# Hybrid two-layer decoder trunk: transfers instead of TensorE for 36 norm transposes, eight b_out accumulations issued during layer 1, and layer 1's first keys moved behind six query projections

## The diff under test

In the six tiles that have four blocks and are followed by four (i = 0 to 5), two of the four n0 transposes and all four n1 transposes are made by transposing transfers from SyncE's queue (n0t, n1t), and VectorE multiplies the result by g in SBUF (n0g, n1g); n1w is the store that n1T had. That is 36 of the 66 blocks' norms. The squares of all layer 0 norms are written to two PSUM banks and no longer to the bf16 buffer, and layer 0's ring for matmuls has six banks. The accumulations of b_out for blocks 25 to 32 are issued by GpSimd at the starts of layer 1's periods 2 to 9, and hb has eight semaphores for four. In layer 1's start, the first tile's keys are projected after six queries and not after four, and ScalarE's step that takes up the finished keys ("kd") is put later in its list.

```diff
@@ -34,6 +34,8 @@
 
 NT1 = 8
 NB1 = 32
+
+LATE_BIAS = 25
 
 
 C_G = 0
@@ -94,9 +96,9 @@
     "dm", "pu", "pl", "fin",
 )
 DMAS = (
-    ["cstd", "pcd", "vecd", "fgd", "posd", "xh"] + ["hb%d" % i for i in range(4)] + ["tb%d" % i for i in range(3)] + ["x%d" % i for i in range(8)]
+    ["cstd", "pcd", "vecd", "fgd", "posd", "xh"] + ["hb%d" % i for i in range(8)] + ["tb%d" % i for i in range(3)] + ["x%d" % i for i in range(8)]
     + ["wl%d" % i for i in range(15)] + ["hs%d" % i for i in range(8)] + ["ys%d" % i for i in range(2)]
-    + ["yl%d" % i for i in range(8)] + ["tq%d" % i for i in range(2)] + ["tk%d" % i for i in range(2)]
+    + ["yl%d" % i for i in range(8)] + ["nt%d" % i for i in range(2)] + ["tq%d" % i for i in range(2)] + ["tk%d" % i for i in range(2)]
     + ["qd%d" % i for i in range(8)] + ["qr%d" % i for i in range(3)]
     + ["xk%d" % i for i in range(2)] + ["pT%d" % i for i in range(2)]
 )
@@ -124,25 +126,51 @@
         rest = nxt[2:]
         steps += [("n0T", i + 1, b) for b in nxt[:2]]
         steps += [("n0s", i + 1, b) for b in rest]
-        rest_T = [("n0T", i + 1, b) for b in rest]
+        if not nxt:
+            for st, b in enumerate(blocks):
+                steps.append(("op", i, b))
+                if st >= 1:
+                    steps.append(("n1s", i, blocks[st - 1]))
+                if st >= 2:
+                    steps.append(("n1T", i, blocks[st - 2]))
+                if st >= 1:
+                    steps.append(("n1y", i, blocks[st - 1]))
+            steps += [("n1s", i, blocks[-1]), ("n1T", i, blocks[-2]), ("n1y", i, blocks[-1]), ("n1T", i, blocks[-1])]
+            break
+        if len(blocks) != 4 or len(nxt) != 4:
+            rest_T = [("n0T", i + 1, b) for b in rest]
+            for st, b in enumerate(blocks):
+                steps.append(("op", i, b))
+                if st == 0:
+                    steps += [("n0y", i + 1, r) for r in rest]
+                if st >= 1:
+                    steps.append(("n1s", i, blocks[st - 1]))
+                if rest_T:
+                    steps.append(rest_T.pop(0))
+                if st >= 2:
+                    steps.append(("n1T", i, blocks[st - 2]))
+                if st >= 1:
+                    steps.append(("n1y", i, blocks[st - 1]))
+            steps += rest_T
+            late = [[("n1s", i, blocks[-1])] + ([("n1T", i, blocks[-2])] if len(blocks) > 1 else [])
+                    + [("n1y", i, blocks[-1])], [("n1T", i, blocks[-1])]]
+            continue
+
+        steps.append(("op", i, blocks[0]))
+        for r in rest:
+            steps += [("n0y", i + 1, r), ("n0t", i + 1, r)]
+        steps += [("op", i, blocks[1]), ("n1s", i, blocks[0]), ("op", i, blocks[2])]
+        steps += [("n0g", i + 1, r) for r in rest]
+        steps += [("n1s", i, blocks[1]), ("op", i, blocks[3])]
+
+        steps += [("n1y", i, blocks[0]), ("n1t", i, blocks[0])]
+        late = [[] for _ in range(len(blocks) + 1)]
         for st, b in enumerate(blocks):
-            steps.append(("op", i, b))
-            if st == 0:
-                steps += [("n0y", i + 1, r) for r in rest]
             if st >= 1:
-                steps.append(("n1s", i, blocks[st - 1]))
-            if rest_T:
-                steps.append(rest_T.pop(0))
+                late[st - 1] += [("n1y", i, b), ("n1t", i, b)]
             if st >= 2:
-                steps.append(("n1T", i, blocks[st - 2]))
-            if st >= 1:
-                steps.append(("n1y", i, blocks[st - 1]))
-        steps += rest_T
-        late = [[("n1s", i, blocks[-1])] + ([("n1T", i, blocks[-2])] if len(blocks) > 1 else [])
-                + [("n1y", i, blocks[-1])], [("n1T", i, blocks[-1])]]
-        if not nxt:
-            for part in late:
-                steps += part
+                late[st - 2].append(("n1s", i, b))
+            late[st + 1] = [("n1g", i, b), ("n1w", i, b)] + late[st + 1]
     return steps
 
 
@@ -150,8 +178,8 @@
 
 
 
-    order = [("k", -1, 0), ("v", -1, 0)] + [("q", 0, j) for j in range(4)] + [("k", 0, 0)]
-    order += [("q", 0, j) for j in range(4, 8)] + [("v", 0, 0)] + [("z", 0, c) for c in range(4)]
+    order = [("k", -1, 0), ("v", -1, 0)] + [("q", 0, j) for j in range(6)] + [("k", 0, 0)]
+    order += [("q", 0, j) for j in range(6, 8)] + [("v", 0, 0)] + [("z", 0, c) for c in range(4)]
 
     def fills(n):
 
@@ -229,6 +257,8 @@
         if what == "sv" and j == 0 and i < NB1:
             if i % 4 == 1:
                 orders["POOL"].append((now, no, ("kcy", i // 4, 0)))
+            if 0 <= LATE_BIAS + i - 2 < NB0 and i >= 2:
+                orders["POOL"].append((now, no, ("ab", LATE_BIAS + i - 2, 0)))
             if i % 4 == 2:
                 orders["SP"].append((now, no, ("yl", i // 4 + 2, 0)))
             if i == 0:
@@ -256,7 +286,9 @@
                 continue
             if name == "rt" and j >= 2 or name == "qc" and j < 2 or name in ("qa", "tq") and j != 1 or name == "qd" and j == 0:
                 continue
-            when = now + (min(lag, 6.0) if i < 0 else lag)
+            when = now + (lag if i >= 0 else 11.5 if name == "kd" else min(lag, 6.0))
+            if name == "kd" and i == 0:
+                when = now + 10.0
             if name == "zs" and (i, j // 4) != (0, 0):
 
                 when = max(when, table)
@@ -388,7 +420,9 @@
 
     yslot = {}
     yprev = {}
-    order = [(s[0][1], s[2]) for s in l0 if s[0] in ("n0s", "n1s")]
+    order = [(s[0][1], s[2]) for s in l0 if s[0] in ("n0y", "n1y")]
+    squares = [(s[0][1], s[2]) for s in l0 if s[0] in ("n0s", "n1s")]
+    by_dma = {(s[0][1], s[2]) for s in l0 if s[0] in ("n0t", "n1t")}
     for no, who in enumerate(order):
         yslot[who] = no % 2
         yprev[who] = order[no - 2] if no >= 2 else None
@@ -397,6 +431,10 @@
 
     def ncol(b):
         return NB0 if b == "h" else b
+
+    def transposed(who):
+
+        return sig["nt%d" % yslot[who]].of(who) if who in by_dma else mm.of(("nT",) + who)
 
     def unit_no(i, k):
         return i * len(UNITS) + k
@@ -477,7 +515,18 @@
                 e.wait_ge(*sig["resid"].of((0, b, 1)))
                 e.dma_start(out=h1_d[128 * (b - 1):128 * b, :], in_=h[:, hslot[b], :]).then_inc(
                     *sig["hs%d" % hslot[b]].inc(b))
-            if what == "n1T":
+            if what in ("n0t", "n1t"):
+
+                who = (what[1], b)
+                e.wait_ge(*sig["ybf"].of(who))
+                if what == "n0t":
+                    e.wait_ge(*mm.of(("z", i - 1, len(UNITS) - 1)))
+                    dst = yT[:, TILE_BLOCKS[i].index(b), :, :]
+                else:
+                    e.wait_ge(*(sig["ys%d" % (b % 2)].of(b - 2) if b >= 2 else mm.of(("fold", 3, 3))))
+                    dst = y1s[:, b % 2, :].rearrange("p (k t) -> p k t", k=8)
+                e.dma_start(out=dst, in_=ybuf[:, yslot[who], :], transpose=True).then_inc(*sig["nt%d" % yslot[who]].inc(who))
+            if what in ("n1T", "n1w"):
                 e.wait_ge(*sig["y1d"].of(b))
                 e.dma_start(out=y1_d[b], in_=y1s[:, b % 2, :]).then_inc(*sig["ys%d" % (b % 2)].inc(b))
 
@@ -507,7 +556,7 @@
         def load_h(n):
             if n >= 5:
                 e.wait_ge(*sig["hs%d" % (n % 5)].of(("out", n - 5)))
-            e.wait_ge(*sig["hb%d" % ((n + 1) % 4)].of(n + 1))
+            e.wait_ge(*sig["hb%d" % ((n + 1) % 8)].of(n + 1))
             e.dma_start(out=h1[:, n % 5, :], in_=h1_d[128 * n:128 * n + 128, :]).then_inc(*sig["x%d" % (n % 5)].inc(("1", n)))
 
         for what, i, j in l1["SP"]:
@@ -585,7 +634,7 @@
             return banks[0]
 
         def ring():
-            b = count[0] % 8
+            b = count[0] % 6
             count[0] += 1
             return [b]
 
@@ -678,6 +727,7 @@
                     r.then_inc(*mm.inc(("op", 0, b, nh)))
 
 
+        emptied[6] = emptied[7] = [("sq", ("1", 32))]
         pj = [0]
 
         def proj_bank():
@@ -802,16 +852,18 @@
                     e.wait_ge(*sig["xh"].of(0))
                 else:
                     e.wait_ge(*sig["x%d" % hslot[b]].of(b))
-                if yprev[who]:
-                    e.wait_ge(*mm.of(("nT",) + yprev[who]))
-                act(ybuf[0:p, yslot[who], :], h[0:p, hslot[b], :], AF.Square, scale=1.0 / 32,
+                no = squares.index(who)
+                if no:
+                    e.wait_ge(*sig["sq"].of(squares[no - 1]))
+                act(ps[0:p, 6:8, :].rearrange("p a n -> p (a n)"), h[0:p, hslot[b], :], AF.Square, scale=1.0 / 32,
                     accum_out=ss[0:p, int(ly), ncol(b):ncol(b) + 1]).then_inc(*sig["sq"].inc(who))
             if what in ("n0y", "n1y"):
                 ly = what[1]
                 who = (ly, b)
                 p = 16 if b == "h" else 128
                 e.wait_ge(*sig["rs"].of(who))
-                e.wait_ge(*sig["sq"].of(who))
+                if yprev[who]:
+                    e.wait_ge(*transposed(yprev[who]))
```

(17 more changed lines are left out.)

## What the kernel has to compute

```python
# D_MODEL = 1024, BATCH = 4, SEQ = 8192
def rms_norm(x, g):
    r = x * lax.rsqrt(jnp.mean(x * x, axis=-1, keepdims=True) + 1e-5)
    return r * g

def even_mixer(y, w_in, w_pool, pool_scale, conv_w, w_out):      # layer 0
    u_a, gate_b, gate_c, h_c, z = split(y @ w_in, [1024, 1024, 1024, 1024, 2048])
    pooled = causal_multiscale_pool(u_a)      # trailing windows 2/4/8/16, minus u_a
    a = einsum("bsgc,gcd->bsgd", pooled, w_pool) * pool_scale
    cu = gate_c * h_c
    v = conv_w[2] * cu + conv_w[1] * shift_right(cu, 1) + conv_w[0] * shift_right(cu, 2)
    return (concatenate([a, gate_b * v]) * silu(z)) @ w_out

def odd_mixer(y, cos, sin, w_in, b_in, sinks, w_out, b_out):     # layer 1
    q, k, v, z = split(y @ w_in + b_in, [1024, 128, 128, 1024])
    q, k = partial_rotary(q, cos, sin), partial_rotary(k, cos, sin)
    attn = sliding_window_gqa_sinks(q, k, v, sinks)   # 16 heads, 2 kv heads, window 128
    return (attn * silu(z)) @ w_out + b_out

h = x
h = h + even_mixer(rms_norm(h, norm_g[0]), ...)
h = h + odd_mixer(rms_norm(h, norm_g[1]), ...)
return rms_norm(h, final_norm_g)
```

## The kernel as it stood

| | before |
|---|---|
| time, median of 3 runs | 1572.06 us |
| time of the profiled execution | 1570.44 us |
| its span, slowest core (all cores 1552.2 to 1568.9) | 1568.9 us |
| TensorE busy | 1450.5 us (92%) |
| VectorE busy | 858.8 us (55%) |
| ScalarE busy | 709.4 us (45%) |
| GpSimd busy | 553.0 us (35%) |
| hardware queue q1, share of the 16 DMA engines | 28.7% |
| software queue q0, share of the 16 DMA engines | 18.8% |

### One profiled run, no edit

The page is one execution under the profiler, slowest core; times in us unless marked ns, Lnnn a source line. Parts: engine busy times, 40 slices in busy tenths (PEclk is TensorE's granted clock), DMA queues, the critical chain, the costliest instruction groups (busy, mean ns, idle before and its releaser), DMA issues.

```text
span 1568.9 us, 30411 instructions; the slowest of 8 cores (1552.2 to 1568.9 us)
## 1 busy us (share of the span) xinstructions
PE 1450.5 (92%) x8712; PEld 718.6 (46%) x8712; DVE 858.8 (55%) x1597; ACT 709.4 (45%) x1398; POOL 553.0 (35%) x943
## 2 busy tenths in 40 slices
PE   3989999999999999999999799857999999999974
PEld 1444444444444444444445544422454554554532
DVE  3446446455455454464463546313777777677675
ACT  3234334334243343343333433214677777777762
POOL 2312122222222222221222232213466557567554
PEclk9999999999999999999999999978999999999997
DMA  8992301602503503403305355696576776766642
GB/s 159 170 188 53 121 1 26 163 0 49 141 1 58 131 1 81 108 1 81 67 1 109 95 89 106 138 143 171 128 165 159 190 172 161 188 174 158 158 103 83
DMA packets 120395, 168.45 MB, mean 107 GB/s; under 512 B 74296, under 2 KB 84248, under 8 KB 116520
## 3 DMA queue, kind: packets, MB, share of 16 engines
q1 hardware_dynamic: 111592, 124.67, 28.7%
q0 software_dynamic: 8208, 41.42, 18.8%
q10 hardware_dynamic: 432, 0.41, 0.1%
HBM read 122.27 MB, written 67.78 MB: 121 GB/s over the span
## 4 chain that ended last, share of the span: by engine, by line
PE 78%; DMA 6%; issue 4%; DVE 4%; ACT 3%; POOL 2%; SPq 1%; ACTq 0%; DVEq 0%; POOLq 0%
PE ps L596 42%; PE ps L676 14%; PE ps L691 10%; PE ps L773 4%; PE ps L739 3%; PE ps L603 3%; DMA y1s<-wpl 2%; DMA PF<-P 1%; DMA XP<-Kc 1%; ACT P L780 1%; ACT L780 1%; PE ps L757 1%; PE ps L759 1%; PE ps L642 1%; DVE ps L1100 1%
## 5 line engine op out<-in xcount | busy, mean ns | idle before, releaser
L596 PE MATMUL ps<-yT,we 128*128 128x512 bf16 (+1 forms) x3456 | 695.8, 363 | 7.0 <-issue 3.6
L596 PEld LDWEIGHTS ps<-yT,we 128*128 128x128 bf16 x3456 | 322.4, 98 | 363.7 <-issue 11.0
L691 PE MATMUL ps<-yL,w 128*128 128x512 bf16 (+1 forms) x1096 | 257.5, 387 | 17.3 <-ACT qs L780 16.2
L676 PE MATMUL ps<-wo,big 128*128 128x512 bf16 x1056 | 234.7, 381 | 2.7 <-DVE big L918 1.7
L780 ACT ACTIVATE P<-ps,nm 128x128 bf16<-128x128 f32 x512 | 145.2, 372 | 68.2 <-DVE nm L921 68.0
L691 PEld LDWEIGHTS ps<-yL,w 128*128 128x128 bf16 x1096 | 105.1, 100 | 139.1 <-issue 32.5
L918 DVE TENSOR_TENSOR h<-ps,h 128x512 f32<-128x512 f32 x130 | 89.2, 686 | 144.8 <-PE ps L676 130.8
L1245 POOL TENSOR_TENSOR big<-SW,SZ 128x512 bf16<-128x512 f32 (+1 forms) x72 | 84.7, 1177 | 220.8 <-DVE SW L918 216.1
L676 PEld LDWEIGHTS ps<-wo,big 128*128 128x128 bf16 x1056 | 102.6, 98 | 122.5 <-issue 6.3
L921 DVE SCALAR_TENSOR_TENSOR SZ<-SU,cstt,SZ 128x512 f32<-128x512 f32 (+1 forms) x144 | 101.8, 707 | 79.0 <-ACT SZ L780 69.4
L918 DVE TENSOR_TENSOR SU<-ps,SZ 128x512 f32<-128x512 f32 (+1 forms) x72 | 46.6, 648 | 175.4 <-PE ps L596 149.6
(11 more groups left out here) (106 smaller groups left out, 1541.2 us busy)
## 6 DMA issues: line engine op xcount, KB each, us to landing
h<-x_ext SPq DMA_DIRECT2D x33, 512.0 KB, 11.4
h1d<-h SPq DMA_DIRECT2D x32, 512.0 KB, 3.7
h1d<-rowc POOLq DMA_DIRECT2D x32, 512.0 KB, 10.7
h<-h1d SPq DMA_DIRECT2D x32, 512.0 KB, 4.7
out<-h SPq DMA_DIRECT2D x32, 512.0 KB, 3.4
y1d<-y1s SPq DMA_DIRECT2D x33, 256.0 KB, 3.2
yL<-y1d SPq DMA_DIRECT2D x33, 256.0 KB, 4.6
we<-wB POOLq DMA_DIRECT2D x8, 1024.0 KB, 17.2
```

Source lines behind the costliest of these rows:

```text
L596: r = e.matmul(out=ps[:, b, 0:n], lhsT=wk[:, kc, :], rhs=src(kc), start=kc == 0, stop=kc == 7)
L676: r = e.matmul(out=ps[:, bk, :], lhsT=big[:, kc, 128 * st:128 * st + 128], rhs=wo[:, kc, 512 * nh:512 * nh + 512], start=o == 0, stop=o == 15)
L691: r = e.matmul(out=ps[:, b, 0:n], lhsT=wk[:, kc, :], rhs=src(kc), start=kc == 0, stop=kc == 7)
```

## Timing with the edit

Faster: a run takes 0.64% less time than it did.

The kernel after the change takes 1561.7 us (median of 10 runs) against 1572.97 us for the kernel before (10 runs): a ratio of 0.9936, 95% interval 0.9918 to 0.9954. It is faster by 11.3 us; 27 us had been forecast. Some executions here and in the experiments were disturbed by a slower state of the chip: the two medians just given include them, while the ratios and the experiments' times leave them out.

The account below looks back on a forecast made before the run. The prediction took TensorE to set the pace in layer 0 and summed -21.2 - 13 + 4 + 1 + 2 = -27 us, giving 1545 us, with a range of 1531 to 1564 us.

Parts of the forecast that it names:

- the price of the eight b_out accumulations: Layer 1: the eight moved accumulations meet a busy DMA, charged at 2 us.
- The transposes in layer 0: Layer 0: 36 blocks of eight transposes leave TensorE, saving 21.2 us, all of it on the path.
- 4 us of new waits: Layer 0: 4 us allowed for waits at the tile boundaries and for the ring of six banks.
- The feared case: Layer 0 tile boundaries: late transposing transfers, 10 us wait at each of six, about 1598 us; slower by over 0.3%: chance 0.09.
- The passage into layer 1: Start of layer 1: 13 of TensorE's 16.2 us wait for a query's eviction on ScalarE expected back.
- the keys' later place: Passage into layer 1: the keys' later place adds 1 us.
- the 7 us allowed: Passage into layer 1: the halo keys' 8 KB transfer, 20.6 us before, should land in some 7 us.
- the wait for the queries: Passage into layer 1: TensorE's 6.4 us wait for the transposed queries stays.

## Afterwards

### Why the prediction was right in two terms and wrong in one

**The direction was right, the size was not.** 1545 us was forecast and 1561.7 us measured; the gain is 11.3 us instead of 27. The main cause is the price of the eight b_out accumulations that were moved into layer 1. It had been put at 2 us, with the remark that they meet a busy DMA. With those eight left out and all else unchanged the kernel took 1530.9 us, a ratio of 0.9752 (0.9714 to 0.9791) to the kernel before, against 0.9936 with them; the stretch from layer 1's first output projection to the end went from 479.3 to 453.2 us (medians of the cores), and it was 455.1 us before the change. So the mis-sized term measured 24 to 26 us in that stretch, not 2, and about 30 us in the time of the slowest core.

**How the accumulations cost that.** The sixteen DMA engines were already loaded in layer 1: in the kernel before, the hardware queue held 66.5% of them in the 130 us after the first output projection (median of the cores). The accumulations add 19.4%. The transposing transfers of the attention probabilities, every one of which GpSimd needs, then land in 6.7 us (median, slowest core) instead of 4.2 us, single ones in 10 and 17 us. Every engine works through its own list in order, so GpSimd's wait becomes ScalarE's and that one TensorE's, and after the waits TensorE's granted clock was 0.86 and 0.87 of full speed in the two worst stretches of 50 us. The issue on GpSimd is not it: with the same eight transfers cut to 128 of 1024 columns the kernel took 1536.2 us and the stretch 455.0 us. Four in place of eight gave 1549.1 us and 465.3 us, halfway. With the eight as plain copies of the same bytes the stretch took 465.9 us. So the price goes with the work of the transfers; no run separates the DMA engines from the memory behind them. The Trainium skill, "DMA: Bandwidth & Descriptors", section "Issuing engines are not separate DMA queues", says that transfers of all issuing engines run on the same sixteen DMA engines and interleave; the traces agree, in that work on GpSimd's queue slowed the transposing transfers on SyncE's queue from 4.2 to 6.7 us.

**The error in method.** The charge of 2 us was not worked out from a row. The rows at hand would have given a warning: the very accumulations whose harm in the passage was counted as a gain (18.0 us to land, an 8 KB transfer at 20.6 us beside them) were assumed harmless in a stretch where TensorE had hardly any wait to spare and many small transfers feed it.

**The transposes in layer 0: right.** 21.2 us less of TensorE's time and 4 us of new waits, so 17.2 us net, had been expected; the end of layer 0 came 15.7 us earlier. With the transposing transfers and the ring of six banks alone, layer 0 ended at 992.9 us for 1007.2 us before, the kernel took 1556.2 us, a ratio of 0.9918 (0.9886 to 0.9949), and nothing was given back later: the transposes alone were worth as much as the whole change. The feared case, transfers that land late at the tile boundaries, did not come: those for the next tile landed within 3.1 to 3.7 us. Those for layer 1's input took up to 13.5 us, and VectorE stood for some, but TensorE did not.

**The passage into layer 1: right in its mechanism, too small by 7 us.** 13 us of TensorE's wait for a query's eviction had been expected back, less 1 us for the keys' later place, and the passage got 19.4 us shorter (97.8 to 78.4 us). The halo keys' 8 KB transfer fell from 20.6 to 1.8 us, not to the 7 us allowed, the whole wait of 16.2 us for ScalarE went, and the wait for the queries, which had been said to stay, fell from 6.4 to 3.9 us. With all accumulations put back into layer 0 the passage took 98.3 us and the 8 KB transfer 20.1 us, so it is the accumulations' absence that does it. The keys' place behind six queries added no 1 us, and brought nothing either, as far as it was tried: with all accumulations in layer 0 the passage took 98.3 us with it and 97.5 us without. Whether it helps once the accumulations are out of the passage was not tried.

**The sum again.** -15.7 in layer 0, -19.4 in the passage and +24.2 in the rest give -10.9 us; 11.3 us less were measured. Moving the accumulations was worth nothing in the end: with them back in layer 0 and all else kept, the kernel took 1561.2 us, with them in layer 1 1561.7 us.

### What to carry to other kernels

When a transfer is moved away from a place where it hurts, work out the new place's price from a row of that place, by the same measure: the share of the DMA engines it will occupy there, the share they already have, and which small transfers the pace hangs on. Work that stands on no compute engine still has a price, and in a program of lists worked in order the price is paid by whoever stands behind the slowest small transfer. Cut the span at marks that all traces share before judging parts of a change; here the total showed 11 us where three parts of 16, 19 and 24 us had happened.

### What the runs showed of the hardware that was not expected

- An accumulating transfer from DRAM to DRAM occupied the DMA engines about twice as much as a plain copy of the same bytes: 18.1% against 8.7% of sixteen engines over 150 us for 3.67 MB in 1008 packets on the slowest cores (19.4% against 10.1% over 130 us, median of the cores), and 9.1 against 6.4 us to land. The profile page's totals of bytes read from HBM don't show it; they are 122.27 MB for both kernels. The Trainium skill, "Collectives: The Full Stack", section "The bandwidth ceiling: the fold count and why AG ≠ RS ≠ AR", says of a reduce-scatter that it isn't slow because the add costs cycles, but because the add needs two source reads. The factor of about two in the engines' share agrees with that; no run here separates the reads.
- The cost to layer 1 followed the share of the engines that GpSimd's queue took, whether it came from copies (10.1%, 465.9 us) or from accumulations (10.9%, 465.3 us). On the five kernels it was 1.1 to 1.35 us for each per cent from 10% up, and only 0.4 us for each at 4.1%; the reason for the slope was not tried.
- A transposing transfer of 256 KB landed in 3.3 us in layer 0 (median of 36) and in 4.2 to 6.7 us in layer 1 (medians of the kernel without and with the late accumulations); its issue alone went from 1.26 to 9.9 us once.
